# Two transformer blocks on one core: the first tiles of two accumulations split ahead, splits and squares interleaved at the second block's inputs, six products moved from GpSimd to VectorE

**Profiler page.** One profiled execution on the slowest core, in us unless ns is written; L12 is line 12 of the kernel. 1 busy time (PEld: TensorE's weight loads), 2 busy tenths in 40 slices (PEclk: granted clock), 3 DMA queues, 4 the chain that ended last, 5 costly groups with the idle time before them and its releaser, 6 DMA issues. The chain is left out here.

```text
span 3790.3 us, 72317 instructions
## 1 busy us (share of the span) xinstructions
PE 3637.9 (96%) x23044; PEld 3283.7 (87%) x23044; DVE 1977.6 (52%) x3327; ACT 1771.1 (47%) x3026; POOL 1884.1 (50%) x1348
## 2 busy tenths in 40 slices
PE   7998999999999999997999999999999999999999
PEld 6888978999899998887958999888888788888889
DVE  5648644355566665335535468555555433334345
ACT  2123444545444444555434455455544455555554
POOL 1005655555444444443315456878777455555533
PEclk9999999999999999998999999999999999999999
DMA  4444443565577765663424655677777777677654
GB/s 157 141 146 130 139 135 126 167 205 173 179 226 227 226 204 168 193 193 118 149 96 135 187 165 165 162 184 186 187 187 185 221 219 216 214 221 215 215 177 159
DMA packets 388740, 672.35 MB, mean 177 GB/s; under 512 B 75968, under 2 KB 76096, under 8 KB 386064
## 3 DMA queue, kind: packets, MB, share of 16 engines
q1 hardware_dynamic: 344304, 630.48, 53.8%
q0 software_dynamic: 44320, 40.32, 5.1%
HBM read 649.53 MB, written 21.10 MB: 177 GB/s over the span
## 5 line engine op out<-in xcount | busy, mean ns | idle before, releaser
L444 ACT ACTIVATE whi<-ring 128x512 fp32r<-128x512 f32 x2180 | 1356.9, 631 | 1391.0 <-PE ps L633 796.1
L457 POOL TENSOR_TENSOR wlo<-ring,whi 128x512 fp32r<-128x512 f32 x724 | 962.1, 1330 | 1098.3 <-ACT whi L444 1097.5
L631 PE MATMUL ps<-xhl,whi 128*128 128x256 f32 x3728 | 1074.8, 288 | 75.8 <-POOL wlo L474 19.3
L457 DVE TENSOR_TENSOR wlo<-ring,whi 128x512 fp32r<-128x512 f32 x722 | 555.8, 772 | 990.4 <-ACT whi L444 980.7
L632 PE MATMUL ps<-xhl,whi 128*128 128x256 f32 x3728 | 1066.9, 286 | 0.0
L633 PE MATMUL ps<-xhl,wlo 128*128 128x256 f32 x3728 | 1066.5, 286 | 0.0
L631 PEld LDWEIGHTS ps<-xhl,whi 128*128 128x128 f32 x3728 | 728.3, 195 | 84.1 <-issue 21.8
L632 PEld LDWEIGHTS ps<-xhl,whi 128*128 128x128 f32 x3728 | 728.5, 195 | 0.2
L633 PEld LDWEIGHTS ps<-xhl,wlo 128*128 128x128 f32 x3728 | 727.9, 195 | 0.0
L735 PE MATMUL ps<-whi,xhl 128*128 128x512 f32 x1376 | 537.9, 391 | 9.8 <-DVE xhl L1235 5.6
L736 PE MATMUL ps<-wlo,xhl 128*128 128x512 f32 x1376 | 537.4, 391 | 0.0
(11 more groups left out here) (234 smaller groups left out, 3959.7 us busy)
## 6 DMA issues: line engine op xcount, KB each, us to landing
ring<-stream SPq DMA_DIRECT2D x2380, 256.0 KB
gates<-arena POOLq DMA_DIRECT2D x16, 1024.0 KB, 6.4
arena<-gates POOLq DMA_DIRECT2D x32, 512.0 KB, 6.4
gates<-arena POOLq DMA_INDIRECT x256
res<-xT SPq DMA_DIRECT2D x4, 512.0 KB, 8.0
res<-xT POOLq DMA_DIRECT2D x1, 2048.0 KB, 11.1
outT<-res POOLq DMA_DIRECT2D x1, 2048.0 KB, 7.7
parked<-outT POOLq DMA_DIRECT2D x1, 2048.0 KB, 10.1
```

The lines of the kernel that those rows point to most:

```text
L444: act.activation(quarters(whi, g), quarters(ring[:, n % SLOTS, :], g), ACT.Copy).then_inc(w_hi, 1)
L457: eng.tensor_tensor(quarters(wlo, g), quarters(ring[:, n % SLOTS, :], g), quarters(whi, g).bitcast(F32), ALU.subtract).then_inc(done, 1)
L631: pe.matmul(out, whi[:, b], hi, start=start, stop=False, **kw)
```

**Starting point.**

| what | us |
|---|---|
| median of three runs | 3788.08 |
| profiled execution | 3791.87 |
| its span | 3790.3 |
| TensorE matmul busy | 3637.9 (96%) |
| VectorE, ScalarE, GpSimd busy | 1977.6, 1771.1, 1884.1 |
| mean granted TensorE clock | 0.981 of full speed |
| decayed keys of a head on GpSimd (L2439), 128x2048, six of them from 297.2 to 415.9 us | 5.137 each (median) |
| expert values begin | about 2962 |

**Reference program.**

```python
# first block
q, k, v, logf = ...                          # HGRN2: 6 heads of 128, chunks of 64 tokens
y_b = scores with decays exp(cumsum(logf))   # queries and keys times decays, per level
merged = sigmoid(g_a)*(y_a@wa) + sigmoid(g_b)*(y_b@wb) + sigmoid(g_c)*(y_c@wc)
x = x + merged @ w_out
x = x + conv_ffn(rms_norm(x, ffn_norm))      # up to 2*5632, conv, silu*b, down to 2048
h = rms_norm(x, final_norm)
# second block
z = rms_norm(h, mix_norm_gain) @ w_in        # 17 panels of 128 columns
h = h + concat([pool_mixer(z), mla(z)]) @ w_out
q = rms_norm(h) @ w_pq                       # routing: top 16 of 128*128 experts, 8 heads
h = h + (gelu(xn @ expert_u.T) * gates) @ expert_v   # all 16384 experts, gates mostly zero
h = h + sigmoid(rms_norm(h) @ w_ple_gate) * (p @ w_ple_proj)
```

**Change tried.** The first tile of the down projection and of the expert values gets its own pair of buffers and is split while the projection before still runs; the first accumulation waits for each PSUM bank instead of all, and for the last FFN tile only at its fourth bank (the SiLU scratch moves from bank 5 to 7). At in2 the low parts of panel 0 are made between the residual tiles, the high parts of panel 1 between the last high tiles, those of panel 2 between the squares, and the sums of squares come after the third panel. In the HGRN2 stage the six decayed-key products go from GpSimd to VectorE, and decays and decayed queries are made in another order. GpSimd stops splitting expert panels at number 29 instead of 32, and 32 instead of 36 panels are projected in three products.

```diff
-OWN = 32
+OWN = 29
-NARROW = OWN + 4
+NARROW = OWN + 3
+        first_down, first_ev = ([first[:, k * T:(k + 1) * T] for k in range(2)] ...)
-        fsilu = ps[:, 5, 0:T]
+        fsilu = ps[:, 7, 0:T]
# TensorE
+                        if first:
+                            pe.wait_ge(evac_done, next(p for p in range(p_end - 4, p_end) if p % 4 == g) + 1)
+                            if g == 3:
+                                last_read()
-            pe.wait_ge(S["ff_out"], FT)
-            pe.wait_ge(evac_done, OUT["in2"])
-            accumulate_all(PANELS["down"], FT, 0)
+            accumulate_all(PANELS["down"], FT, 0, OUT["in2"], first_down, lambda: pe.wait_ge(S["ff_out"], FT))
             project_split(PANELS["in2"] + 1, OUT["in2"] + 1, None)
+            project_split(PANELS["in2"] + 2, OUT["in2"] + 2, None)
             folded_sums(2, sq_final)
             folded_sums(3, nx(), 5)
-            pe.wait_ge(evac_done, OUT["pg"])
-            accumulate_all(PANELS["ev"], NK, FT)
+            accumulate_all(PANELS["ev"], NK, FT, OUT["pg"], first_ev, lambda: None)
# VectorE
+                d = hds[h % 2].rearrange("p (l t) -> p l t", t=T)
+                tell("hg_ek", tt(d, d, hk[:, h * T:(h + 1) * T].unsqueeze(1).to_broadcast([P, 8, T]), ALU.mult))
-                if h + 1 < HG:
-                    decayed_queries(h + 1)
                 rest_last(dve, n)
...
+                if h == 0:
+                    decayed_queries(1)
                 rest_last(dve, n + 2)
+                if h + 2 < HG:
+                    decayed_queries(h + 2)
                 dve.wait_ge(S["hg_o"], h + 1)
+            tile_rest(0, gff, 0, buffers=first_down)        # after the first FFN pairs
+            def first_rests(b):
+                if b in (2, 4):
+                    rest_one(dve, PANELS["in2"], b - 1)
-            add_all(PANELS["down"] + FT, res, 0, rows1, "mix2")
-            rests(dve, PANELS["in2"])
-            rests(dve, PANELS["in2"] + 1)
+            add_all(PANELS["down"] + FT, res, 0, rows1, "mix2", first_rests)
+            rests(dve, n + 1)
...
+                if j == NK - 3:                             # expert panel 125
+                    for k in range(2):
+                        gate(k)
+                    tile_rest(0, A, FT, buffers=first_ev)
# ScalarE
+            act.wait_ge(S["ff_out"], 1)
+            fn(first_down[0], gff[:, 0:T], ACT.Copy).then_inc(tile_hi, 1)
+                if 11 <= m < 14:
+                    high_quarter(act, PANELS["in2"] + 1, m - 11)
-            squares(res, nx(), KD)
-            high_parts(act, PANELS["in2"] + 1)
-            high_parts(act, PANELS["in2"] + 2)
+            high_quarter(act, PANELS["in2"] + 1, 3)
+            for q in range(4):
+                c = slice(4 * q * T, 4 * (q + 1) * T)
+                sq_c.link(fn(nx()[:, c], res[:, c], ACT.Square))
+                high_quarter(act, PANELS["in2"] + 2, q)
# GpSimd
-            def decayed_keys(h):
-                pool.wait_ge(S["hg_eq"], h + 1)
-                d = hds[h % 2].rearrange("p (l t) -> p l t", t=T)
-                ek.link(pool.tensor_tensor(d, d, hk[...].unsqueeze(1).to_broadcast([P, 8, T]), ALU.mult))
-            for q in range(1, 4):
+            for q in (1, 2):
                 fold(pool, 2, sq_final, q)
-            rests_loop(pool, PANELS["in2"] + 1, 16)
+            rests(pool, PANELS["in2"] + 1)
+            fold(pool, 2, sq_final, 3)
+            rests_loop(pool, PANELS["in2"] + 2, 15)
```

More of the change, by code:

```diff
@@ L246, in two_blocks_kernel @@
         ylo_all = within("ylo_all", Y0, KD * T, F32R)
+        first_down, first_ev = ([first[:, k * T:(k + 1) * T] for k in range(2)]
+                                for first in (within("first_down", 12288, 2 * T, F32R), within("first_ev", NK * T, 2 * T, F32R)))
         arena2 = sb("arena2", [P, ARENA2])
@@ L722, in split_residual, with accumulate_all @@
                         project_split(n + j, p + j, None, i, x=x)
-            def accumulate_all(n, count, tiles_before):
+            def accumulate_all(n, count, tiles_before, p_end, first_tile, last_read):
                 def one(k, i=None, first=False, end=False):
@@ L731, in one @@
                         quarter_ready(n + k, g, i, 4)
+                        if first:
+                            pe.wait_ge(evac_done, next(p for p in range(p_end - 4, p_end) if p % 4 == g) + 1)
+                            if g == 3:
+                                last_read()
                         w = slice(g * BANK, (g + 1) * BANK)
                         for b in range(2):
-                            hi, lo = (a[k % 2][:, b * P:(b + 1) * P] for a in (thi, tlo))
+                            hi, lo = (a[:, b * P:(b + 1) * P] for a in (first_tile if first else (thi[k % 2], tlo[k % 2])))
                             pe.matmul(ps[:, 4 * b + g, :], hi, whi[:, w], start=first, stop=False)
@@ L993, in _ @@
             project_split(PANELS["in2"] + 1, OUT["in2"] + 1, None)
+            project_split(PANELS["in2"] + 2, OUT["in2"] + 2, None)
             folded_sums(2, sq_final)
             folded_sums(3, nx(), 5)
-            split_loop(PANELS["in2"] + 2, OUT["in2"] + 2, 9)
+            split_loop(PANELS["in2"] + 3, OUT["in2"] + 3, 8)
             sum_squares(4, sq, 4)
@@ L1602, in ffn_pair, with tile_rest @@
                 tell("ff_out", tt(out, fsilu, fb, ALU.mult))
+            tile_c = Count(dve, tile_lo)
+            def tile_rest(k, src, before, i=None, per=4, buffers=None):
+                dve.wait_ge(tile_hi, turn(i, per, before + k + 1))
+                c = src[:, k * T:(k + 1) * T] if i is None else src[:, bass.ds(i * (per * T) + k * T, T)]
+                hi, lo = buffers or (thi[k % 2], tlo[k % 2])
+                tile_c.mark(tt(lo, c, hi.bitcast(F32), ALU.subtract))
             for u in range(2):
                 ffn_pair(u)
+            tile_rest(0, gff, 0, buffers=first_down)
             with dve.Fori(0, FT // 2 - 1) as i:
@@ L1612, in _, with add_all @@
                     c.leave(FT // 2 - 1)
-            def add_all(n, src, r, rows, name):
+            def add_all(n, src, r, rows, name, between=None):
                 dve.wait_ge(panel_done, n)
@@ L1625, in add_all @@
                             tile_low(dve, name, m)
+                    if between:
+                        between(b)
                 for m in (KD - 2, KD - 1):
                     tile_low(dve, name, m)
[L1629 to L1635, removed]
             def accumulation_rests(n, count, src, before):
-                tile_rest(0, src, before)
                 turns = (count - 1) // 4
@@ L1652, in _ @@
             accumulation_rests(PANELS["down"], FT, gff, 0)
-            add_all(PANELS["down"] + FT, res, 0, rows1, "mix2")
-            rests(dve, PANELS["in2"])
-            rests(dve, PANELS["in2"] + 1)
-            for q in range(1, 4):
-                fold(dve, 3, nx(), q)
+            def first_rests(b):
+                if b in (2, 4):
+                    rest_one(dve, PANELS["in2"], b - 1)
+            add_all(PANELS["down"] + FT, res, 0, rows1, "mix2", first_rests)
+            n = PANELS["in2"]
+            rests(dve, n + 1)
+            fold(dve, 3, nx(), 1)
+            rest_one(dve, n + 2, 1)
+            fold(dve, 3, nx(), 2)
+            fold(dve, 3, nx(), 3)
+            rest_one(dve, n + 2, 3)
+            rest_one(dve, n + 3, 1)
             dve.wait_ge(rms_ss, 4)
@@ L1664, in _ @@
             rms_c["ms"].link(stt(r12, ps[:, 4, 0:T], 1.0 / D, rstd[:], ALU.mult, ALU.add))
-            rests(dve, PANELS["in2"] + 2)
+            rest_one(dve, PANELS["in2"] + 3, 3)
             dve.wait_ge(rms_rt, 4)
@@ L1670, in _ @@
             ang, krg, cos, sin, kro = rope
[L1671 to L1674, removed]
             def project2(j):
-                if 2 <= j < 16:
+                if 3 <= j < 16:
                     rests(dve, PANELS["in2"] + j + 1)
@@ L1684, in project2 @@
                     step.mark(stt(res[:, c], res[:, c], pc("final", j), r1, ALU.mult, ALU.mult))
-            for j in range(12):
+            for j in range(6):
+                project2(j)
+            dve.wait_ge(pos_in, 16)
+            L(dve.tensor_copy(ang, posi))
+            L(ts(ang, ang, con[0:64, CC["invfreq"]:CC["invfreq"] + 1], None, ALU.mult))
+            tell("rp_angle", reduce_angle(ang, krg))
+            for j in range(6, 12):
                 project2(j)
@@ L1891, in _, with expert @@
             evac.base, evac.k = OUT["eu"] + NARROW, 0
-            with dve.Fori(0, (NK - NARROW) // 4) as i:
+            def expert(j, i=None):
+                rests_all(dve, PANELS["eu"] + j + 1, i, 4)
+                dve.wait_ge(panel_done, turn(i, 4, PANELS["eu"] + j + 1))
+                c = A[:, j * T:(j + 1) * T] if i is None else A[:, bass.ds(i * (4 * T) + j * T, T)]
+                evac.link(dve.tensor_reduce(c, ps[:, j % 4, :].rearrange("p (a t) -> p t a", a=2), AX.X, ALU.add))
+            turns = (NK - NARROW) // 4 - 1
```

(50 more changed lines are left out.)

**Estimate beforehand.** The prediction took TensorE, 96% busy, to bound the kernel, so that time could come only from its gaps and the slow clock after them. Terms -6 - 5 - 8 - 3 = -22 gave some 3766 us; it forecast 3767 us, range 3753 to 3782.

**Effect.** The edit hardly moved the run time (-0.22%).

| | before | after |
|---|---|---|
| median | 3788.38 us (14 runs, 3782.76 to 3792.51) | 3779.11 us (14 runs, 3777.11 to 3781.53) |
| ratio | | 0.9978, 95% interval 0.9970 to 0.9985 |
| span of the profiled execution | 3790.3 us | 3778.1 us |
| TensorE busy | 3637.9 us | 3634.6 us |

The account below looks back on a forecast made before the run.

Parts of the forecast that it names:

- the start of the down projection -6: Start of the down projection: splitting the first tile long before removes a 5.6 us wait and part of the slow clock, -6 us.
- the start of the expert values -5: Start of the expert values: one wait of 4.1 us removed by an early first tile, with some clock, -5 us.
- the second block's inputs -8: Start of in2: low parts made between the tiles take most of a 10.1 us wait and little of the clock, -8 us.
- HGRN2 -3: HGRN2 stage: GpSimd's low parts sooner and queries ahead, against 18 us more on VectorE; -3 us, either sign possible.
- The queries are made ahead: HGRN2 stage: decayed queries made ahead, counted with GpSimd's sooner low parts toward the -3 us; no size of its own.
- the wider panels: Four wider panels, forecast to be worth under 1 us.
- The other side: HGRN2: VectorE becomes the limit, its 18 us nearly whole on TensorE's path, in2's gain half lost: 3792 us; slower, chance 0.07.

**Why the prediction was wrong.**

The prediction forecast 3767 us from four terms: the start of the down projection -6, the start of the expert values -5, the second block's inputs -8, HGRN2 -3. The kernel measured 3779.11 us against 3788.38 before, 9.3 us less.

**The main cause.** The change won 19.0 us at three borders and lost about half of it in the HGRN2 stage. With that stage alone put back the kernel took 3769.67 us, 9.4 less by the medians; in the traces the stage took 157.7 us against 144.7 before, 13 more. The loss comes from the place of one copy in VectorE's queue. The copy takes a head's output out of the PSUM bank that the next head's scores overwrite. The change put the decayed queries and the decayed keys of two heads on, 6.7 us of products, ahead of it. So TensorE waited for the copy 19.5 us in five waits, against 3.0 us before. With the copy moved ahead of those products, and nothing else changed, the kernel took 3766.33 us and the stage 142.2 us.

**The step that failed: HGRN2, -3 us.** The prediction weighed the load of the engines: 18 us of products from GpSimd to VectorE, against low parts that GpSimd delivers sooner and queries made ahead of time. In place of -3 us the stage cost 9.4 us by the medians and 13.0 in the traces. The products themselves were sized well: the six took 17.5 us on VectorE, 2.92 us each where 3.0 was estimated. The low parts did come sooner: TensorE's waits for GpSimd's in this stage went from 5.5 us to none. What the prediction had not read was the queue. An engine that is 76% busy (121.94 us of 160 after the change) still delays TensorE if the one small operation that is due stands behind work that is not. "The queries are made ahead" was counted as a gain; made ahead of the copy, they were the loss. With the copy first the stage gained 2.5 us, close to the 3 us forecast; which part of that the keys brought and which the earlier queries was not separated.

The Trainium skill, "TensorE: Matmul & The Clock Gate", section "Architectural detail: the array is 16× 32×32, not 1× 128×128", says that the queues of ScalarE and VectorE are strictly first in, first out. The trace agrees: the head's output was done at about 357.8 us, and the copy ran at 362.67, right behind the products.

**A second part: the clock.** In the same stage the mean granted clock falls from 0.97 to 0.91 (298 to 458 us). After a wait of 5.47 us the 32 score products took 6.68 us: the granted clock was 0.50, the lower of its two levels (1.2 GHz), from 363.3 to 368.0 us, and 1.00 (2.4 GHz) from 369.7. With the copy first, after 0.61 us, they took 3.81 us at 1.00. The four groups of scores behind the long waits took 5.28 to 6.68 us, together 8.3 more than at 3.81 each. TensorE's waits between 295 and 460 us grew by only about 8 us (from 18.4 to 26.5). The two come to more than 13; on the other side stands the first head's stretch, 300 to 325 us, where the clock went from 0.80 to 1.00. No run held the clock fixed to show its part alone.

**Down projection, -6 us: right in mechanism, of about the size.** The wait of 5.6 us for the first tile is down to 1.3 us in two waits, and the clock around it went from 0.83 to 1.00. The stretch from HGRN2's end to the end of the down projection shrank by 9.5 us, by 8.5 us with HGRN2 put back, and by 6.7 us in the kernel with the two first tiles and the two sizes alone.

**Expert values, -5 us and under 1 us for the wider panels: right in mechanism.** The wait of 4.1 us is gone, and the clock between 2940 and 2980 us is 1.00 instead of 0.91. In single profiled executions the stretch from the routing products to the end of the values is 8.3 to 11.6 us shorter, but such stretches give more than the medians: in the kernel with the two first tiles and the two sizes alone, this stretch and that of the down projection are 18.3 us shorter together, while its median is 13.7 us lower (3774.92 us against 3788.63). The prediction had 12 us for both borders. How the 13.7 us divide between the two borders, and what each of the two sizes brings, was not tried.

**The second block's inputs, -8 us: too large.** The wait of 10.1 us is gone, and the stretch is 6.5 us shorter. The first panel still runs with gaps: TensorE is busy 12.1 of 20 us at a clock of 0.71. The prediction had ScalarE's tiles set the pace there; TensorE's listed waits are for VectorE, 3.9 us for the residual and 4.0 us for the low tiles, and VectorE is busy 17.8 of those 20 us, ScalarE 16.4. And 1.6 to 1.9 us come back between the attention and the query panels in every kernel with the new order (328.0 to 328.2 us, against 326.3 and 326.4 without it). Why is open; TensorE's listed waits there are the same. Two kernels that differ in this part alone are 5.3 us apart (3769.67 and 3774.92 us).

The three terms that were right in sign came to 19 us in the prediction, and to 19.0 us in the kernel with HGRN2 put back. That they agree so closely is partly luck: the two borders brought more than forecast and the inputs less. The other side was thought of, VectorE as the limit of HGRN2, but as a matter of load, and a slower kernel had a chance of 0.07.

**What to carry to other kernels.**

When work moves to another engine or earlier in a queue, ask which operation in that queue another engine waits for, and what now stands ahead of it; the engine's busy share does not tell. Work made ahead of need belongs behind the operation that frees a buffer, not ahead of it: here 6.7 us of such work, on the wrong side of a copy of 0.42 us, undid about half of what three borders had won. A first tile of its own, split while the stage before still runs, can take away the wait at a border and the slow clock behind it: here 5.6 us went to 1.3 and 4.1 to none, and the clock around them from 0.83 and 0.91 to 1.00.

**What the runs showed of the hardware.**

In HGRN2, VectorE's products with two inputs in SBUF and GpSimd's low parts slowed each other where they overlapped. By shape, VectorE in the stage (298 to 458 us) before, then after; busy us, mean ns of one, then idle before:

```profile
L1235 DVE TENSOR_TENSOR arena<-arena 128x1024 f32<-128x1024 f32 x10 | 12.3, 1225 | 9.9 <-ACT arena L1986 9.8
```

```profile
L1240 DVE TENSOR_TENSOR arena<-arena 128x2048 f32<-128x2048 f32 x6 | 17.5, 2921 | 0.2
L1240 DVE TENSOR_TENSOR arena<-arena 128x1024 f32<-128x1024 f32 x10 | 16.1, 1607 | 4.2 <-ACT arena L2018 3.9
```

The same decayed queries took 1225 ns when GpSimd waited for them, and 1607 when it made low parts at the same time; GpSimd's low parts went from 1340 to 1670 ns in the mean, and the three beside the products at the second head's end took 2397 each:

```profile
356.64 7.12 POOL L476 TENSOR_TENSOR wlo<-ring,whi 128x512 fp32r<-128x512 f32 x3 [4.73 <-ACT whi L446]
```

The kernel with the copy moved ahead shows it on the same three products, at the first head's end with GpSimd idle and at the second's with GpSimd at work:

```profile
329.65 4.81 DVE L1240 TENSOR_TENSOR arena<-arena 128x1024 f32<-128x1024 f32 x3
353.14 6.99 DVE L1240 TENSOR_TENSOR arena<-arena 128x1024 f32<-128x1024 f32 x3
352.26 5.72 POOL L476 TENSOR_TENSOR wlo<-ring,whi 128x512 fp32r<-128x512 f32 x3 [5.74 <-ACT whi L446]
```

The Trainium skill, "GPSIMD Engine Reference", section "Key points", says that GpSimd shares its SBUF interfaces with VectorE and contends with VectorE's instructions that have two SBUF inputs. The trace agrees: these products have two. An operation moved from GpSimd to VectorE thus also lengthens the work that it now runs beside. Other work got shorter in the same stage: VectorE's small products of 128x128, 64 before and 65 after, went from 34.5 to 23.6 us, more than the 3.8 us that the queries lost.
